# Gate pieces sent at slot 61 as 120 and 8 rows, the last tile in two sets of columns

## The chip, the cores and the metric

The kernel runs on the 8 cores of one Trainium2 chip, the same program on each, with no exchange between them. Each core has TensorE (matmuls; PE in the rows, PEld its weight loads), VectorE (DVE), ScalarE (ACT), GpSimd (POOL) and SyncE (SP), and 16 DMA engines for transfers between its memory (HBM) and the on-chip SBUF. The time is the device time of the slowest core in microseconds. Three runs of the kernel before took 428.81, 428.88 and 430.53 us, median 428.88.

## What is computed

One layer of a diffusion backbone over 512 tokens of width 1024: a token mixer (gated MLP beside attention), then a product-key expert retrieval, with modulation vectors computed from a conditioning vector `c`. Only the end of it matters here:

```python
gt2 = silu(c) @ w_mod[:, 5*D:6*D] + b_mod[5*D:6*D]      # the gate, one row of 1024
hx2 = modulate(rms_norm(x, g_pre2), sh2, sc2)
q   = hx2 @ w_pq                                         # picks 16 experts for each of 4 pairs of heads
y   = sum_k gw[t, k] * gelu(u_exp[idx[t, k]] . hx2[t]) * v_exp[idx[t, k]]
out = x + gt2 * rms_norm(y, g_post2)
```

All of it is in float32. The expert tables have 16384 rows of `u` and of `v`, each 1024 wide.

## The kernel before

Each core owns 64 tokens, which stand on 128 partitions: 64 tokens by two halves. In the expert stage each half has four of the eight heads with 16 experts each, so there are 64 slots (`SLOTS`, numbered from 0). In the other stages, a tile named `*_nat` holds [64 tokens x 1024 columns] as [128 x 512], the lower partitions columns 0 to 511, the upper ones 512 to 1023; `half_rows(h, b)` is the half h of PSUM bank b.

**The expert stage.** GpSimd sends an indirect DMA (a gather) for each slot n, which brings one row of `u` and `v` (8 KB) for each of 128 partitions into ring buffer n % 8 of `uv` (1 MB in all). VectorE makes the dot product (L1234) when the gather has landed, ScalarE its gelu (L919), VectorE a diagonal matrix from it (L1241), and TensorE multiplies that with the `v` half and adds to bank 6 (L720: four instructions per slot, since a float32 matmul is two instructions and there are two halves). A gather may be sent when the slot 8 before it has been used. Once the start is past, the order on the engines is written out by hand, as loops over n in each engine's block. After the slots in `UNREAD` (57 to 62) TensorE makes a matmul whose result nobody reads (L724).

**The weights.** They come on SyncE's queue as pieces of 1 MB, in the order `LOADS`, into the slots of `raw`; `piece_loaded` waits for one, `piece_used` counts those that TensorE has done with. `BEFORE` says which piece must be done with before a slot is written again.

**The gate.** `gt2` (1024 x 1024 weights, 4 MB) has the row tiles k = 0 to 7. `wide` computes it with the same result in all 64 rows: bias first, then for each k two matmuls, one per half. Pieces 0 and 1 (k = 0 to 3) are loaded early and used at slot 38 (`GATE_AT`). The rest is `late`: piece 2 (k = 4, 5; 1 MB) and pieces 3 and 4 (k = 6 and k = 7; 512 KB each). SyncE sends these when the gather of slot 62 has landed.

**The end.** When the matmuls of slot 63 are done, ScalarE squares y (L927), TensorE sums the squares (`y_sums`, L730), ScalarE takes the root (L765), VectorE the reciprocal (L1260). Beside this VectorE multiplies y by the gain (L1258), then by the gate (L1262, waits for all eight k's), then applies the root and adds x (L1263). SyncE and ScalarE each store one half of the output. In `wide("gt2", range(2, 5), silu_c, between=y_sums)` the sums stand behind the matmuls of k = 4.

Of the kernel before, what the change touches and what calls it, by code (L numbers as in the profile page):

```python
# [18 lines left out]
ALU = mybir.AluOpType  # L19
# [3 lines left out]
P = 128  # L23
# [30 lines left out]
COLS = 32  # L54

# [6 lines left out]
UNREAD = range(SLOTS - 7, SLOTS - 1)  # L62
# [12 lines left out]
parts = lambda c: 1 if c in ("uk", "uv") else 4 if c in WIDE else 5 if c == "gt2" else 2  # L75
pieces = lambda *chunks: [(c, h) for c in chunks for h in range(parts(c))]
late = [("gt2", h) for h in range(2, 5)]
# [52 lines left out]
def layer(nc, inp, out):  # L130
    with ExitStack() as top:
        sems = {}

        def sem(name):
            if name not in sems:
                sems[name] = top.enter_context(nc.semaphore(name))
            return sems[name]
# [116 lines left out]
        def st(n, i=1):  # L254
            return stat[:, n:n + i]
# [16 lines left out]
        def piece_loaded(eng, c, h):  # L272
            i = PIECE_AT[c, h]
            eng.wait_ge(w_in[SLOT_OF[i]], 16 * LOAD_OF[i])
# [5 lines left out]
        def proj_done(eng, c):  # L280

            eng.wait_ge(piece_used, PIECE_AT[c, parts(c) - 1] + 1)
# [18 lines left out]
        half_rows = lambda h, b: PS[h * OWN:(h + 1) * OWN, b, :]  # L301
        folded = lambda ap: ap.rearrange("p (n h t) -> p h n t", n=4, h=2)
# [6 lines left out]
        def _(sp):  # L309
            sp.dma_start(vecs[:, :], inp["vecs"]).then_inc(sem("vecs_in"), 16)  # L310
            for c, h in LOADS:
                i = PIECE_AT[c, h]
                if (c, h) == late[0]:

                    sp.wait_ge(uv_in[(SLOTS - 2) % N_UV], 16 * ((SLOTS - 2) // N_UV + 1))
# [6 lines left out]
                src = inp[c][h] if c != "gt2" or h < 3 else inp[c][3][:, (h - 3) * D:(h - 2) * D]  # L322
# [11 lines left out]
            sp.wait_ge(sem("out_done"), 1)  # L334
            sp.dma_start(out[:, 0:CH], y_out[0:OWN, :]).then_inc(sem("stored"), 16)
            sp.wait_ge(sem("stored"), 16)
# [38 lines left out]
        def _(pe):  # L375
# [24 lines left out]
            def wide(c, quarters, tokens, between=None):  # L400

                b = PROJ.index(c) % 2
                for q in quarters:
                    if q == 0:
                        stack_free(c)
                        if c in ROW_OF:
                            spread_rows(c, b, stop=False)
                    piece_loaded(pe, c, q)
                    w = loaded(c, q).rearrange("p (k n) -> p k n", k=2)
                    ks = range(2 * q, 2 * q + 2) if c != "gt2" or q < 3 else [q + 3]  # L410
                    for k in ks:
                        for h in range(2):
                            last = nc.tensor.matmul(half_rows(h, b), tokens[:, k, 0:OWN] if c != "gt2" else tokens[:, k, 0:1].to_broadcast([P, OWN]), w[:, k - ks[0], h * CH:(h + 1) * CH], start=k == 0 and c not in ROW_OF, stop=k == KD - 1)  # L413
                        if between and k == 2 * quarters[0]:
                            between()
                    last.then_inc(piece_used, 1)

# [289 lines left out]
            for n in range(SLOTS):  # L707
# [6 lines left out]
                if n == GATE_AT:  # L714
                    spread("g_post2")
                    wide("gt2", (0, 1), silu_c)
# [16 lines left out]
            wide("gt2", range(2, 5), silu_c, between=y_sums)  # L733

        @block.scalar
        def _(act):
# [193 lines left out]
            act.wait_ge(sem("out_done"), 1)  # L930
            act.dma_start(out[:, CH:D], y_out[OWN:P, :]).then_inc(sem("stored_act"), 16)
            act.wait_ge(sem("stored_act"), 16)

        @block.vector
        def _(dve):
# [325 lines left out]
            proj_done(dve, "gt2")  # L1261
            chain(nc.vector.tensor_tensor(z[:, :], stack_bank("gt2"), z[:, :], ALU.mult))  # L1262
            nc.vector.scalar_tensor_tensor(out=y_out[:, :], in0=z[:, :], scalar=st(S_YR), in1=x1_nat[:, :], op0=ALU.mult, op1=ALU.add).then_inc(sem("out_done"), 1)  # L1263
# [81 lines left out]
```

## Time and profile before

| | |
|---|---|
| median of 3 runs | 428.88 us |
| the profiled execution | 428.64 us |
| its span on the slowest core (4) | 426.7 us |
| spans of the eight cores | 421.7 to 426.7 us |
| TensorE busy | 313.3 us, 73% |
| VectorE busy | 186.0 us, 44% |
| moved by DMA | 138.8 MB, 325 GB/s over the span |

The span is the time from the first to the last instruction of a core; 1.9 us of the execution's time lie outside it. The DMA engines are busy to 90% and more in all of 40 equal slices but the first and the last two. The granted clock is TensorE's, 1.00 being 2.4 GHz and 0.50 being 1.2 GHz.

### The profile page before, as it was taken

To read this page: it belongs to the slowest core of one execution; us is meant where nothing else is said; L and a number is where in the kernel's file an instruction comes from. 1 tells how busy PE (TensorE), PEld (TensorE's weight loads), DVE (VectorE), ACT (ScalarE), POOL (GpSimd) and SP (SyncE) were. 2 spreads that over 40 slices of the span, in tenths; PEclk is the share of its full clock that TensorE was granted. 3 is DMA by queue.
4 is the path that set the end of the run, shared out by engine and by line. 5 is a ranking of instruction groups with operands and counts; after the bars stand their busy time and mean duration, and the time that the engine had idled before them with its cause. 6 is when DMAs were issued, how large, how long until landed. Compare 5 with 4: busy or idle time off the path is not lost.

```text
span 426.7 us, 3580 instructions; the slowest of 8 cores (421.7 to 426.7 us)
## 1 busy us (share of the span) xinstructions
PE 313.3 (73%) x1266; PEld 116.5 (27%) x1266; DVE 186.0 (44%) x451; ACT 77.7 (18%) x182; POOL 86.0 (20%) x77
## 2 busy tenths in 40 slices
PE   1769899999999995868119656776565794666875
PEld 0258666633344221223102210221011120010211
DVE  0074634222330121034459568644885354444551
ACT  1023214151341100012302210300030000000020
POOL 1030000000000000001503543434434424443100
PEclk9999999999999998789657675865556578555597
DMA  8999999999999999999999999999999999999963
GB/s 222 335 340 342 319 342 336 339 323 351 344 329 348 343 344 339 326 344 341 334 351 343 342 341 323 340 338 333 334 346 345 334 305 333 339 340 341 346 188 109
DMA packets 20452, 138.82 MB, mean 325 GB/s; under 512 B 2561, under 2 KB 3009, under 8 KB 4306
## 3 DMA queue, kind: packets, MB, share of 16 engines
q1 hardware_dynamic: 10992, 71.28, 49.8%
q0 software_dynamic: 9216, 67.11, 46.1%
q8 instruction: 10, 0.16, 0.2%
q10 hardware_dynamic: 226, 0.20, 0.1%
q14 instruction: 8, 0.07, 0.1%
HBM read 138.32 MB, written 0.26 MB: 325 GB/s over the span
## 4 chain that ended last, share of the span: by engine, by line
DMA 48%; PE 39%; DVE 6%; issue 4%; ACT 1%; SPq 0%; POOL 0%; DVEq 0%; ACTq 0%; POOLq 0%
DMA uv<-in_experts,idx 37%; PE PS L413 10%; PE PS L389 7%; DMA raw<-in_o 7%; PE PS L720 4%; PE PS L482 4%; DMA raw<-in_mod 3%; DMA raw<-in_gt 2%; PE PS L600 2%; PE PS L599 2%; PE PS L460 1%; PE PS L440 1%; PE PS L641 1%; DVE wkv L299 1%; PE PS L530 1%
## 5 line engine op out<-in xcount | busy, mean ns | idle before, releaser
L720 PE MATMUL PS<-uv,diag 128*64 128x512 f32 x256 | 104.3, 914 | 76.9 <-DVE diag L1241 76.8
L371 POOL DMA_INDIRECT uv<-in_experts,idx x64 | 80.5, 1257 | 262.3 <-DVE idx L1144 147.9
L1234 DVE SCALAR_TENSOR_TENSOR uv<-uv,h2n 128x1024 f32<-128x1024 f32 x64 | 78.5, 1227 | 80.9 <-DMA uv<-in_experts,idx 80.5
L720 PEld LDWEIGHTS PS<-uv,diag 128*64 128x64 f32 x256 | 17.7, 180 | 154.1 <-DVE diag L1241 133.0
L919 ACT ACTIVATE dots<-dots 128x1 f32<-128x1 f32 x64 | 12.9, 202 | 170.8 <-DVE uv L1234 170.6
L389 PE MATMUL PS<-raw,silu_c 128*32 128x512 f32 x160 | 23.5, 691 | 14.3 <-DMA raw<-in_mod 14.3
L1241 DVE TENSOR_SCALAR diag<-stacked_i,dots,gate_w 128x64 f32<-128x64 f32 x64 | 20.0, 312 | 3.2 <-ACT dots L919 3.2
L482 PE MATMUL PS<-wkv,xT_all 128*128 128x192 f32 x96 | 18.4, 351 | 3.2 <-DVE wkv L299 3.2
L389 PE MATMUL PS<-raw,h2T 128*64 128x512 f32 x64 | 18.7, 735 | 0.8 <-ACTq L762 0.8
L482 PEld LDWEIGHTS PS<-wkv,xT_all 128*128 128x128 f32 x96 | 17.0, 206 | 6.5 <-DMA xT_all<-in_xT_all 4.8
L413 PE MATMUL PS<-raw,hT 128*64 128x512 f32 x72 | 16.5, 598 | 0.0
L1086 DVE TENSOR_TENSOR stk<-PS,rows_in 128x512 f32<-128x512 f32 x6 | 4.1, 691 | 19.6 <-PE PS L389 19.5
L413 PE MATMUL PS<-raw,silu_c 128*64 128x512 f32 x32 | 10.8, 835 | 2.1 <-DMA raw<-in_gt 2.1
L1040 DVE TENSOR_REDUCE top_s<-PS 128x1 f32<-128x768 f32 x4 | 3.8, 958 | 17.8 <-PE PS L600 17.8
L969 DVE TENSOR_REDUCE ssum<-sq 128x128 f32<-128x1024 f32 x6 | 11.3, 1907 | 0.6 <-ACT sq L778 0.4
L389 PE MATMUL PS<-raw,hT 128*128 128x512 f32 x24 | 11.1, 605 | 0.0
L389 PEld LDWEIGHTS PS<-raw,silu_c 128*32 128x32 f32 x160 | 4.0, 115 | 25.2 <-issue 18.7
L943 DVE TENSOR_TENSOR modT<-PS,vecs 128x8 f32<-128x8 f32 x4 | 0.7, 164 | 22.1 <-PE PS L460 22.1
L389 PEld LDWEIGHTS PS<-raw,h2T 128*64 128x64 f32 x64 | 5.6, 174 | 13.5 <-issue 12.4
L748 ACT COPY stk<-PS 128x512 f32<-128x512 f32 x8 | 4.7, 586 | 25.0 <-PE PS L389 25.0
L1114 DVE TENSOR_TENSOR spare<-PS,gt_nat 128x512 f32<-128x512 f32 x1 | 0.7, 692 | 16.4 <-ACT squares_out L870 16.4
L299 POOL TENSOR_TENSOR wkv<-raw,a 128x768 f32<-128x768 f32 x2 | 3.6, 1820 | 20.8 <-DVEq L960 20.8
(249 smaller groups left out, 342.5 us busy)
## 6 DMA issues: line engine op xcount, KB each, us to landing
raw<-in_mod SPq DMA_DIRECT2D x20, 1024.0 KB, 21.3
raw<-in_pq SPq DMA_DIRECT2D x8, 1024.0 KB, 34.7
raw<-in_ga SPq DMA_DIRECT2D x4, 1024.0 KB, 23.8
xT_all<-in_xT_all SPq DMA_DIRECT2D x3, 1024.0 KB, 29.9
raw<-in_v SPq DMA_DIRECT2D x3, 1024.0 KB, 18.8
raw<-in_u SPq DMA_DIRECT2D x3, 1024.0 KB, 17.6
raw<-in_pa SPq DMA_DIRECT2D x3, 1024.0 KB, 21.4
raw<-in_o SPq DMA_DIRECT2D x3, 1024.0 KB, 27.5
```

The costliest lines, as they stand in the source:

```text
L299: return engine.tensor_tensor(wkv[:, v, rows, :], w, a1[:, rows, v:v + 1].to_broadcast([P, HALF, KV]), ALU.mult)
L371: nc.gpsimd.indirect_dma_start(out=uv[:, n % N_UV, :], out_offset=None, in_=inp["experts"], in_offset=bass.IndirectOffsetOnAxis(ap=idx[:, ...
L389: last = nc.tensor.matmul(stack_bank(c)[rows, :], columns[:, k, 0:width], w[:, k - h * HALF, :], start=k < groups, stop=k >= KD - groups)
L413: last = nc.tensor.matmul(half_rows(h, b), tokens[:, k, 0:OWN] if c != "gt2" else tokens[:, k, 0:1].to_broadcast([P, OWN]), w[:, k - ks[0] ...
L482: last = nc.tensor.matmul(kv_bank(t // 2)[:, t % 2, :], xT_all[:, t // 2, k, t % 2 * P:(t % 2 + 1) * P], wkv[:, int(t >= NXT), k, :], star ...
L599: nc.tensor.matmul(PS[:, b + n, 0:k1 - k0], q, ckvT[:, k0:k1], start=True, stop=False)
L600: last = nc.tensor.matmul(PS[:, b + n, 0:k1 - k0], qr, krT[0:ROPE, k0:k1], start=False, stop=True)
L720: last = nc.tensor.matmul(half_rows(h, 6), diag[:, n % 8, :], uv[:, n % N_UV, D + h * CH:D + (h + 1) * CH], start=n == 0, stop=n == SLOTS - 1)
L919: nc.scalar.activation(dots[:, n:n + 1], dots[:, n:n + 1], ACT.Gelu_apprx_tanh).then_inc(sem("acts_set"), 1)
L969: nc.vector.tensor_reduce(ssum[:, t * P:(t + 1) * P], sq[t % 2][:, :, :].rearrange("p k t -> p t k"), AX.X, ALU.add).then_inc(sem("ssum_se ...
L1234: nc.vector.scalar_tensor_tensor(out=u, in0=u, scalar=1.0, in1=h2n[:, :], op0=ALU.mult, op1=ALU.mult, accum_out=dots[:, n:n + 1]).then_inc ...
L1241: nc.vector.tensor_scalar(diag[:, n % 8, :], stacked_i[:, :], dots[:, n:n + 1], gate_w[:, n:n + 1], ALU.mult, ALU.mult).then_inc(sem("diag ...
```

## The change

SyncE sends the late gate pieces when the gather of slot 61 has landed, no longer at that of slot 62. Each is sent by two DMAs, one for partitions 0 to 119 and one for the last 8, on a semaphore of its own that counts to 32. The tile k = 7 is now two pieces, 4 and 5, of 512 columns each: set n = 0 has the first 256 columns of both halves of the output, set n = 1 the last 256 (`GATE_COLS`; the host lays the columns out for it). `gate(q)` takes the place of `wide` for `gt2`: the gate stands in two banks, one for each set, and each matmul has 256 columns. `y_sums` comes ahead of all the late pieces. VectorE finishes set 0 and then set 1, and each set is stored on its own. `UNREAD` reaches to slot 63.

```diff
@@ -59,7 +62,7 @@
 STACK_AFTER, TURN_AFTER, QUERY_AFTER, SCORE_AFTER, READ_AFTER = 3, 4, 6, 7, 9
 CHOOSE_AT, CHOOSE_STEPS, SOFT_STEP = {1: 1, 2: 12, 3: 27}, 7, 4
 GATE_AT = 38
-UNREAD = range(SLOTS - 7, SLOTS - 1)
+UNREAD = range(SLOTS - 7, SLOTS)
 
 
 C_BMOD, C_C, C_PRE1, C_GQ, C_GKV, C_SGU, C_END = 0, 16, 32, 40, 42, 43, 51
@@ -72,9 +75,10 @@
 
 ORDER = ["mod2", "mod3", "mod0", "mod1", "latent", "v0", "uq", "uk", "v1", "u", "ga", "mod8", "gb", "mod9", "pa", "mod4", "mod5", "pb", "mod6", "mod7", "o", "pq0", "pq1", "pq2", "pq3", "gt2"]
 WIDE = ("u", "ga", "gb", "pa", "pb", "o")
-parts = lambda c: 1 if c in ("uk", "uv") else 4 if c in WIDE else 5 if c == "gt2" else 2
+parts = lambda c: 1 if c in ("uk", "uv") else 4 if c in WIDE else 6 if c == "gt2" else 2
 pieces = lambda *chunks: [(c, h) for c in chunks for h in range(parts(c))]
-late = [("gt2", h) for h in range(2, 5)]
+late = [("gt2", h) for h in range(2, 6)]
+GATE_COLS = {0: (0, 2 * D), 1: (0, 2 * D), 2: (0, 2 * D), 3: (0, D), 4: (D, D + CH), 5: (D + CH, 2 * D)}
 
 
 USED = pieces(*ORDER[:ORDER.index("mod7")]) + [("mod7", 0)] + pieces("o") + [("mod7", 1)] + pieces("pq0", "pq1", "pq2", "pq3", "gt2")
@@ -397,23 +414,37 @@
                     turn(between)
                 half(c, 1, tokens, OWN)
 
-            def wide(c, quarters, tokens, between=None):
+            def wide(c, quarters, tokens):
 
                 b = PROJ.index(c) % 2
                 for q in quarters:
                     if q == 0:
                         stack_free(c)
-                        if c in ROW_OF:
-                            spread_rows(c, b, stop=False)
                     piece_loaded(pe, c, q)
                     w = loaded(c, q).rearrange("p (k n) -> p k n", k=2)
-                    ks = range(2 * q, 2 * q + 2) if c != "gt2" or q < 3 else [q + 3]
+                    ks = range(2 * q, 2 * q + 2)
                     for k in ks:
                         for h in range(2):
-                            last = nc.tensor.matmul(half_rows(h, b), tokens[:, k, 0:OWN] if c != "gt2" else tokens[:, k, 0:1].to_broadcast([P, OWN]), w[:, k - ks[0], h * CH:(h + 1) * CH], start=k == 0 and c not in ROW_OF, stop=k == KD - 1)
-                        if between and k == 2 * quarters[0]:
-                            between()
+                            last = nc.tensor.matmul(half_rows(h, b), tokens[:, k, 0:OWN], w[:, k - ks[0], h * CH:(h + 1) * CH], start=k == 0, stop=k == KD - 1)
                     last.then_inc(piece_used, 1)
+
+            def gate(q):
+
+
+
+                if q == 0:
+                    stack_free("gt2")
+                    stack_taken(pe, "pq3")
+                    for n in range(2):
+                        for h in range(2):
+                            nc.tensor.matmul(gate_half(h, n), ident[0:ROWS, ROW_OF["gt2"] + h:ROW_OF["gt2"] + h + 1].to_broadcast([ROWS, OWN]), rows_in[0:ROWS, n * COL:(n + 1) * COL], start=True, stop=False)
+                piece_loaded(pe, "gt2", q)
+                for k in (range(2 * q, 2 * q + 2) if q < 3 else (6,) if q == 3 else (7,)):
+                    for n in range(2) if q < 4 else (q - 4,):
+                        for h in range(2):
+                            at = k % 2 * D + h * CH + n * COL if q < 4 else h * COL
+                            last = nc.tensor.matmul(gate_half(h, n), silu_c[:, k, 0:1].to_broadcast([P, OWN]), loaded("gt2", q)[:, at:at + COL], start=False, stop=k == KD - 1)
+                last.then_inc(piece_used, 1)
 
             def mod(c, between=None):
                 half(c, 0, silu_c, COLS)
@@ -312,14 +321,21 @@
                 i = PIECE_AT[c, h]
                 if (c, h) == late[0]:
 
-                    sp.wait_ge(uv_in[(SLOTS - 2) % N_UV], 16 * ((SLOTS - 2) // N_UV + 1))
+                    sp.wait_ge(uv_in[(SLOTS - 3) % N_UV], 16 * ((SLOTS - 3) // N_UV + 1))
+                if (c, h) in late:
+
+                    a, b = GATE_COLS[h]
+                    sp.wait_ge(piece_used, BEFORE[i] + 1)
+                    for rows in (slice(0, FEW), slice(FEW, P)):
+                        sp.dma_start(loaded(c, h)[rows, 0:b - a], inp[c][min(h, 3)][rows, a:b]).then_inc(sem(f"gate_in{h}"), 16)
+                    continue
                 if BEFORE[i] is not None:
 
                     sp.wait_ge(piece_used, BEFORE[i] + 1)
                 elif SLOT_OF[i] == N_RAW + 3:
 
                     sp.wait_ge(sem("kv_full"), NKT)
-                src = inp[c][h] if c != "gt2" or h < 3 else inp[c][3][:, (h - 3) * D:(h - 2) * D]
+                src = inp[c][h]
                 sp.dma_start(loaded(c, h)[:, 0:src.shape[1]], src).then_inc(w_in[SLOT_OF[i]], 16)
                 if h == 1 and c in ("latent", "mod0", "mod1"):
                     for g in [("latent", "mod0", "mod1").index(c)]:
@@ -730,7 +762,9 @@
                     last = nc.tensor.matmul(half_rows(h, 4)[:, 0:1], stacked_i[:, :], st(S_Y), start=True, stop=True)
                 last.then_inc(sem("y_ssq"), 1)
 
-            wide("gt2", range(2, 5), silu_c, between=y_sums)
+            y_sums()
+            for q in range(2, 6):
+                gate(q)
 
         @block.scalar
         def _(act):
@@ -1258,9 +1293,11 @@
             chain(nc.vector.tensor_tensor(z[:, :], bank(6), g2_nat[:, :], ALU.mult))
             dve.wait_ge(sem("y_root"), 1)
             chain(nc.vector.reciprocal(st(S_YR), st(S_YR)))
-            proj_done(dve, "gt2")
-            chain(nc.vector.tensor_tensor(z[:, :], stack_bank("gt2"), z[:, :], ALU.mult))
-            nc.vector.scalar_tensor_tensor(out=y_out[:, :], in0=z[:, :], scalar=st(S_YR), in1=x1_nat[:, :], op0=ALU.mult, op1=ALU.add).then_inc(sem("out_done"), 1)
+            for n in range(2):
+                mine = slice(n * COL, (n + 1) * COL)
+                dve.wait_ge(piece_used, PIECE_AT["gt2", 4 + n] + 1)
+                chain(nc.vector.tensor_tensor(z[:, mine], gate_bank(n), z[:, mine], ALU.mult))
+                nc.vector.scalar_tensor_tensor(out=y_out[:, mine], in0=z[:, mine], scalar=st(S_YR), in1=x1_nat[:, mine], op0=ALU.mult, op1=ALU.add).then_inc(sem("out_done"), 1)
 
 
 def rope_tables(order):
@@ -1305,6 +1342,7 @@
     for name, w in (("u", w_in[:, 0:OFF_V]), ("ga", w_in[:, OFF_GA:OFF_GB]), ("gb", w_in[:, OFF_GB:]), ("pa", np.asarray(w_pa)[0]), ("pb", np.asarray(w_pb)[0]),
                     ("o", np.asarray(w_o)[0]), ("gt2", w_mod[:, 5 * D:6 * D])):
         shared[name] = np.ascontiguousarray(w.reshape(4, 2, P, D).transpose(0, 2, 1, 3).reshape(4, P, 2 * D))
+    shared["gt2"][3, :, D:] = shared["gt2"][3, :, D:].reshape(P, 2, 2, COL).transpose(0, 2, 1, 3).reshape(P, D)
     shared["latent"] = in_pieces(w_in[:, OFF_Q:OFF_GA])
     heads = w_uq.reshape(Q_RANK, HEADS, NOPE + ROPE)
     by_kind = np.concatenate([heads[:, :, :NOPE].reshape(Q_RANK, -1), heads[:, :, NOPE:].reshape(Q_RANK, -1)], axis=1)
```

**The order on SyncE**, the last rows of its queue. Before (`gt2` pieces, then the output):

```order
L323 DMA raw<-in_gt2 128x2048 x2
L323 DMA raw<-in_pq2 128x2048 x2
L323 DMA raw<-in_pq3 128x2048 x2
L323 DMA raw<-in_gt2 128x2048
L323 DMA raw<-in_gt2 128x1024 x2
L335 DMA out_0<-y_out_95 64x512
```

Now, with the same names:

```order
L339 DMA raw<-in_pq3 128x2048 x2
L330 DMA raw<-in_gt2 120x2048
L330 DMA raw<-in_gt2 8x2048
L330 DMA raw<-in_gt2 120x1024
L330 DMA raw<-in_gt2 8x1024
L330 DMA raw<-in_gt2 120x512
L330 DMA raw<-in_gt2 8x512
L330 DMA raw<-in_gt2 120x512
L330 DMA raw<-in_gt2 8x512
L352 DMA out_0<-y_out_95 64x256 x2
```

The three late transfers have become eight and the store two; nothing ahead of them moved.

**The order on TensorE**, its last rows, from the fillers of slot 61 on (`x_nat,ones` are the fillers, `uv,diag` the slots, `stat,stacked_i` the sums of squares, `raw,silu_c` the gate). Before:

```order
L724 MATMUL PS<-x_nat,ones 64x512 x2
L720 MATMUL PS<-uv_49,diag_83 64x512 x2
L724 MATMUL PS<-x_nat,ones 64x512 x2
L720 MATMUL PS<-uv_49,diag_83 64x512 x2
L413 MATMUL PS<-raw,silu_c 64x512 x2
L730 MATMUL PS<-stat,stacked_i 64x1 x2
L413 MATMUL PS<-raw,silu_c 64x512 x6
```

Now:

```order
L756 MATMUL PS<-x_nat,ones 64x512 x2
L752 MATMUL PS<-uv_49,diag_83 64x512 x2
L756 MATMUL PS<-x_nat,ones 64x512 x2
L752 MATMUL PS<-uv_49,diag_83 64x512 x2
L756 MATMUL PS<-x_nat,ones 64x512 x2
L762 MATMUL PS<-stat,stacked_i 64x1 x2
L446 MATMUL PS<-raw,silu_c 64x256 x16
```

A filler pair has come in behind slot 63, the two matmuls of k = 4 have gone behind the sums, and the eight late matmuls of 512 columns are sixteen of 256.

**The order on VectorE**, its last rows. Before:

```order
L1258 TENSOR_TENSOR z_73<-PS,g2_nat_74 128x512
L1260 RECIPROCAL stat<-stat 128x1
L1262 TENSOR_TENSOR z_73<-PS,z_73 128x512
L1263 SCALAR_TENSOR_TENSOR y_out_95<-z_73,stat,x1_nat_76 128x512
L131 UNCONDITIONAL_BRANCH
```

Now:

```order
L1293 TENSOR_TENSOR z_73<-PS,g2_nat_74 128x512
L1295 RECIPROCAL stat<-stat 128x1
L1299 TENSOR_TENSOR z_73<-PS,z_73 128x256
L1300 SCALAR_TENSOR_TENSOR y_out_95<-z_73,stat,x1_nat_76 128x256
L1299 TENSOR_TENSOR z_73<-PS,z_73 128x256
L1300 SCALAR_TENSOR_TENSOR y_out_95<-z_73,stat,x1_nat_76 128x256
```

The two instructions that finish the output have become two for each set of columns.

## Rows read from the trace of the kernel before

**Rows 1.** List of cores: span and mean granted clock.

```profile
core 4: 426.7 us, clock 0.797
```

**Rows 2.** Chain that ended last, core 4: start us, us, what.

```profile
391.65 17.34 DMA uv<-in_experts,idx
...
409.00 7.45 DMA raw<-in_gt
```

**Rows 3.** Timeline of core 4, its tail: start us, us, engine, line, operation [idle before].

```profile
406.12 1.22 DVE L1234 SCALAR_TENSOR_TENSOR uv<-uv,h2n 128x1024 f32<-128x1024 f32 x1 [0.89 <-DMA uv<-in_experts,idx]
...
409.00 1.28 SPq L323 DMA_DIRECT2D raw<-in_gt  x3
...
411.50 1.23 DVE L1234 SCALAR_TENSOR_TENSOR uv<-uv,h2n 128x1024 f32<-128x1024 f32 x1 [0.66 <-DMA uv<-in_experts,idx]
...
413.37 1.08 PE L720 MATMUL PS<-uv,diag 128*64 128x512 f32 x4 [0.55 <-DVE diag L1241]
...
416.50 1.08 PE L413 MATMUL PS<-raw,silu_c 128*64 128x512 f32 x4 [2.05 <-DMA raw<-in_gt]
...
417.50 4.47 PE L413 MATMUL PS<-raw,silu_c 128*64 128x512 f32 x12
...
423.59 0.52 SPq L335 DMA_DIRECT2D out<-y_out  x1
```

**Rows 4.** Windows of core 4: us; five engines busy; granted clock, DMA share, GB/s.

```profile
408.72:410.22 1.50, 1.39 (x8) 0.21 (x4) 1.21 (x2) 0.00 (x0) 0.00 (x0) 1.00 0.06 27
...
411.12:411.72 0.60, 0.60 (x4) 0.14 (x2) 0.22 (x1) 0.00 (x0) 0.00 (x0) 1.00 0.58 164
...
418.00:419.00 1.00, 1.00 (x4) 0.24 (x2) 0.16 (x1) 0.00 (x0) 0.00 (x0) 0.50 0.51 205
```

**Rows 5.** Timeline of core 1, its tail.

```profile
409.39 1.23 DVE L1234 SCALAR_TENSOR_TENSOR uv<-uv,h2n 128x1024 f32<-128x1024 f32 x1 [0.67 <-DMA uv<-in_experts,idx]
...
413.13 0.28 PE L730 MATMUL PS<-stat,stacked_i 128*64 128x1 f32 x4
...
413.27 1.06 PE L413 MATMUL PS<-raw,silu_c 128*64 128x512 f32 x4
...
415.77 1.08 PE L413 MATMUL PS<-raw,silu_c 128*64 128x512 f32 x4 [0.16 <-DMA raw<-in_gt]
416.97 0.69 DVE L1262 TENSOR_TENSOR z<-PS,z 128x512 f32<-128x512 f32 x1 [2.90 <-PE PS L413]
```

**Rows 6.** Timeline of core 7: issue of the gate pieces, matmuls on the last.

```profile
408.21 2.62 SPq L323 DMA_DIRECT2D raw<-in_gt  x3
...
418.50 1.08 PE L413 MATMUL PS<-raw,silu_c 128*64 128x512 f32 x4 [0.17 <-DMA raw<-in_gt]
```

**Rows 7.** Timeline of core 2: dot products 61 and 63, issue of the gate pieces.

```profile
403.73 1.23 DVE L1234 SCALAR_TENSOR_TENSOR uv<-uv,h2n 128x1024 f32<-128x1024 f32 x1 [1.29 <-DMA uv<-in_experts,idx]
...
407.49 3.26 SPq L323 DMA_DIRECT2D raw<-in_gt  x3
...
409.89 1.23 DVE L1234 SCALAR_TENSOR_TENSOR uv<-uv,h2n 128x1024 f32<-128x1024 f32 x1 [0.58 <-DMA uv<-in_experts,idx]
```

**Rows 8.** Instructions of 256 columns, core 4: those of line 530, a group of VectorE.

```profile
L530 PE MATMUL PS<-raw,hT x16: 379/379/430, 58.9 to 62.2; 128*64 128x256 f32 x16
...
L978 DVE TENSOR_TENSOR zc<-PS,stat 128x256 f32<-128x256 f32 x3 | 1.3, 425 | 0.1
```

**Rows 9.** Windows of core 2, as in group 4.

```profile
408.73:409.03 0.30, 0.00 (x0) 0.00 (x0) 0.03 (x2) 0.20 (x1) 0.00 (x0) 0.81 0.13 55
409.03:409.33 0.30, 0.00 (x0) 0.00 (x0) 0.29 (x1) 0.00 (x0) 0.00 (x0) 0.81 0.07 27
```

**Rows 10.** DMA queues of core 4 from 201 to 213 us: q1 SyncE's, q0 gathers.

```profile
q1 hardware_dynamic: 341, 2.45, 58.5%
q0 software_dynamic: 210, 1.58, 41.3%
```

**Rows 11.** Window of core 1, as in group 4.

```profile
410.00:411.00 1.00, 0.71 (x4) 0.00 (x0) 0.73 (x3) 0.32 (x2) 0.00 (x0) 1.00 0.99 410
```

More of the change, by code:

```diff
@@ L54 @@
 COLS = 32
+FEW = 120
+GATE_SIGNALS = 32
+COL = CH // 2
 PRODUCT_AT = {2: 2, 16: 3}
@@ L273, in piece_loaded @@
             i = PIECE_AT[c, h]
[L274 removed]
+            if (c, h) in late:
+                eng.wait_ge(sem(f"gate_in{h}"), GATE_SIGNALS)
+            else:
+                eng.wait_ge(w_in[SLOT_OF[i]], 16 * LOAD_OF[i])
         def loaded(c, h):
@@ L313, in _ @@
                 if (c, h) == late[0]:
-                    sp.wait_ge(uv_in[(SLOTS - 2) % N_UV], 16 * ((SLOTS - 2) // N_UV + 1))
+                    sp.wait_ge(uv_in[(SLOTS - 3) % N_UV], 16 * ((SLOTS - 3) // N_UV + 1))
+                if (c, h) in late:
+                    a, b = GATE_COLS[h]
[3 more added lines that the diff above has]
+                    continue
                 if BEFORE[i] is not None:
@@ L332, in _ @@
                     sp.dma_start(rows_in[0:ROWS, :], inp["rows"]).then_inc(sem("rows_in"), 16)
-            sp.wait_ge(sem("out_done"), 1)
-            sp.dma_start(out[:, 0:CH], y_out[0:OWN, :]).then_inc(sem("stored"), 16)
-            sp.wait_ge(sem("stored"), 16)
+            for n in range(2):
+                sp.wait_ge(sem("out_done"), n + 1)
+                sp.dma_start(out[:, n * COL:(n + 1) * COL], y_out[0:OWN, n * COL:(n + 1) * COL]).then_inc(sem("stored"), 16)
+            sp.wait_ge(sem("stored"), 32)
         @block.gpsimd
@@ L715, in _ @@
                     spread("g_post2")
-                    wide("gt2", (0, 1), silu_c)
+                    gate(0)
+                    gate(1)
                 pe.wait_ge(sem("diag_set"), n + 1)
@@ L929, in _ @@
             root(st(S_YR), PS[:, 4, 0:1], D, "y_root")
-            act.wait_ge(sem("out_done"), 1)
-            act.dma_start(out[:, CH:D], y_out[OWN:P, :]).then_inc(sem("stored_act"), 16)
-            act.wait_ge(sem("stored_act"), 16)
+            for n in range(2):
+                act.wait_ge(sem("out_done"), n + 1)
+                act.dma_start(out[:, CH + n * COL:CH + (n + 1) * COL], y_out[OWN:P, n * COL:(n + 1) * COL]).then_inc(sem("stored_act"), 16)
+            act.wait_ge(sem("stored_act"), 32)
         @block.vector
@@ L1260, in _ @@
             chain(nc.vector.reciprocal(st(S_YR), st(S_YR)))
-            proj_done(dve, "gt2")
-            chain(nc.vector.tensor_tensor(z[:, :], stack_bank("gt2"), z[:, :], ALU.mult))
-            nc.vector.scalar_tensor_tensor(out=y_out[:, :], in0=z[:, :], scalar=st(S_YR), in1=x1_nat[:, :], op0=ALU.mult, op1=ALU.add).then_inc(sem("out_done"), 1)
+            for n in range(2):
+                mine = slice(n * COL, (n + 1) * COL)
+                dve.wait_ge(piece_used, PIECE_AT["gt2", 4 + n] + 1)
+                chain(nc.vector.tensor_tensor(z[:, mine], gate_bank(n), z[:, mine], ALU.mult))
+                nc.vector.scalar_tensor_tensor(out=y_out[:, mine], in0=z[:, mine], scalar=st(S_YR), in1=x1_nat[:, mine], op0=ALU.mult, op1=ALU.add).then_inc(sem("out_done"), 1)
 def rope_tables(order):
```

2 lines of the change are left out of this document (added).

## Prediction

> **What bounds the kernel now.** I read the list of cores first: core 4 is the slowest, 426.7 us [rows 1]. The change touches only the last tenth of the run and one place in the middle, so next comes the chain of work that ended last. On core 4 it is the expert gathers until 409.00, then a gate transfer of 7.45 us, then gate matmuls [rows 2]. The timeline gives the handover in detail [rows 3]: the dot product of slot 61 starts at 406.12 (its gather has landed), SyncE sends three gate pieces at 409.00, when the gather of slot 62 lands, the dot product of slot 63 starts at 411.50, its matmuls at 413.37. They are over at 414.45, and TensorE then waits until 416.50 for the first gate piece. The other twelve gate instructions begin at 417.50 and take 4.47, and SyncE issues the store at 423.59. From there to the end of the span are 3.1 us.
>
> Two stalls can be read there. From 408.72 to 410.22 the share of the 16 DMA engines is 0.06, which is one engine out of sixteen: the last gathers are finished by one laggard, and fifteen engines lie idle. The gate pieces, issued at 409.00, show up in the share only from about 411.12, 2.1 us after the issue [rows 4]. The second stall is the clock. After the wait of 2 us the granted clock goes from 1.00 to 0.50 (2.4 to 1.2 GHz), as it stands from 418.00 on [rows 4], and the gate matmuls run at half speed. Core 1, whose pieces came with shorter waits, shows the tail at the full clock: 409.39 dot product 63, 413.13 sums of squares, 413.27 the next gate matmul, the last k at 415.77, and the multiplication that waits for it at 416.97 [rows 5].
>
> **The change, part by part.**
>
> *Sending at slot 61.* On core 4 the issue moves from 409.00 to 406.12, by 2.9 us. Before, the first piece was there 7.5 us after the issue [rows 3], and on core 7 the matmul on the last piece began 10.3 us after it, the longest that I found [rows 6]. With the new issue the first would be there by 413.6 and the last by 416.4 on core 4.
>
> *Eight DMAs for three.* Three issues took 1.28 us on core 4 and 3.26 on core 2 [rows 3, 7], so 0.43 to 1.09 each. Eight take 3.4 to 8.7 us; no row shows an issue of 120 or 8 rows, and these are the nearest. At the upper end the eighth leaves at 414.8 and lands some 2 us later, at 417. Only the two stores stand behind them on SyncE, and these are due at 420.
>
> *The gate matmuls stand behind the sums of squares.* Before, the first k of the late pieces stood ahead of them. Now all four k's (4 to 7) come behind. The sums start 3.74 us after dot product 63 [rows 5], so at 415.24 on core 4 if the gather lands as before, and the gate at 415.38. A group of four 512-column instructions takes 1.08 [rows 3]. In 256 columns, sixteen instructions of a single half start between 58.9 and 62.2, 0.22 apart [rows 8]; four of 512 in a row would be 1.7, and since they take 1.08 the two halves run side by side: 0.86 per k and 0.2 of tail. Cutting into 256 columns keeps the columns per k, so I take 0.86. If weight loads came to bind, no pair would be cheaper than two single ones, 1.72 per k; L530 loads weights at every 0.22, so I choose 0.86. From the first gate matmul to the DVE that waits for the last: three times 0.86 and 1.20 (416.97 less 415.77, rows of core 1) are 3.8, so 419.2 in place of 422.1. The due times of the pieces are then 415.4 for the first and about 418.6 for the last. The pieces have 1.5 to 2 us to spare, and TensorE, no longer the transfers, sets the end.
>
> *Filler matmuls after slot 63.* They follow the slot's own at 413.37 + 0.86 = 414.2 and are over by 415.1, ahead of 415.24: no cost at the full clock. At half clock they would hold the sums back by some 0.7 us. Together with the end of the wait they close the gap of 2 us behind which the clock fell, so I take the clock that the core had before it.
>
> *Two sets of columns.* DVE takes 425 ns for 256 columns out of PSUM [rows 8], 690 for 512: two small ones cost more than a large one. Set 0 is ready 0.43 before set 1, each set needs about 0.95 (0.43 and an estimated 0.49, with gaps), so the end is 0.43 before plus 1.9 and some 0.1, against 1.5 in one piece: a gain of nothing to 0.1. Only at half clock, where the sets are 0.86 apart, does it bring 0.4. The second store is issued about when the one store would be (its own issue of 0.52, [rows 3], is shorter than the distance between the sets). I put both at zero.
>
> *The first four k's at slot 38* are cut in the same way. TensorE waits there for diagonals in every slot, so this is hidden; uncovered it would be well under 1 us.
>
> *What it does to the gathers.* This is the price I can't read. All of the tail now hangs on the gather of slot 63, so a delay D of it is paid in full. Lower bound 0: the laggard engine is left alone and the others have finished. Upper bound: an engine with gather work left must share. On core 2 slot 61 lands at 403.73, so gate data flows from 405.8; the share is 0.13 (two engines) up to 409.03 and 0.07 (the laggard) after it [rows 9]. The second slowest engine has thus 3.2 us of gather left. Where both queues had work, from 201 to 213 us, the gathers had 41.3% and the weights 58.5% of the engines' time [rows 10]: a fair share, so what is left takes up to twice as long, until 412.2, and with the 0.6 us or so from the last data (409.33) to the landing (409.89, [rows 7, 9]) 412.8. D is 0 to 2.9 on core 2. On core 4 gate data starts at 408.2, half a microsecond before the laggard is alone: 0 to 0.5, if the laggard is spared. I take 0.9 to 1.0 for core 2 and 0.3 for core 4. The Trainium skill ("DMA: Bandwidth & Descriptors", Queues, rings and completion order) says that each engine takes turns between its queues packet by packet; that speaks against this change, and by it alone D on core 2 would be at its upper end. What these rows show of the shares agrees with it.
>
> **Sum.** Core 4: 423.59 becomes 420.7 (419.2 and 1.5), the span 423.8, with D 424.1. Core 2, at its clock of 0.81 [rows 9]: 409.89 and 3.9 to the sums, 0.1, four k's of 1.06 with the tail 4.6, DVE 1.5, store to end 3.1, makes 423.1; with D 424.0, and 426.0 at its upper bound. I take 424.2 for the slowest core, 2.5 less than 426.7. The profiled execution took 428.64 with this span; the median of the three runs is 428.88, so I expect 426.4 us.
>
> **Rivals.**
>
> 1. *The split spares no laggard.* Nothing in the trace shows on which engines 120 or 8 rows go. If the slow engine gets gate rows, it has the end of slot 62 and all of slot 63 to do when gate data starts at 408.2 on core 4, 2.7 us (up to 410.9, 0.6 ahead of the landing), and takes twice that: D 2.7, span 426.6, time 429: no change. For it: transfers of 128 rows put all sixteen engines to work, at a share of 0.99 [rows 11]. Against it: 120 does divide by fifteen. The Trainium skill (same page, Why a DMA increments its semaphore by 16 and not by 1) has the engine count as the largest divisor up to 16, on the lowest engines, so fifteen for 120 rows: by that D is near 0 for the last engine. It also says (Latency and other measured facts) that engine 7 is usually slow as well as 15; that one would get gate rows, and D would lie between. No row of before can show either.
> 2. *The clock falls anyway.* At 0.50 from the sums on, the gate takes 6.9 in place of 3.4 on core 4 and DVE gives 0.4 back: 426.9 with D 0.3 is 427.2, time 429.3: no change. For it: core 4 fell there before. Against it: it had stood still for 2 us first, and core 1, whose gaps are all well below that, kept groups of 1.06 to 1.08 to the end [rows 5].
> 3. *Slower: the gate rows go ahead of the gathers.* An engine gets 9 rows of 16 KB, 147 KB, at 25.6 GB/s (the 410 GB/s of core 1 in a slice with only gate rows in flight [rows 11], over 16 engines) 5.8 us. If these passed ahead of the gather rows, D would be 5.8, span 429.6, time 431.8. It decides from D = 2.9 on (no change) and makes the kernel slower by over 0.5% from 5.0. Against it: the shares of 41.3 and 58.5% [rows 10].
> 4. *The pieces still come last.* Smaller transfers, more of them, and a D of nothing: if the last is there 12.5 us after the issue or later, the transfers bind again. At 15 us the gain is gone.
>
> **How the numbers follow.** 0.5% of 428.88 is 2.1 us, about what a measurement tells from no change. Forecast 0.58 (425.0 to 427.2; 0.53 of it faster by over 2.1, 0.05 short of it), rival 1 0.18 (same), rival 2 0.11 (0.09 same, 0.02 slower with a D above 2), rival 3 0.08 (0.07 slower, 0.01 same), rival 4 0.05 (0.03 slower, 0.02 same). Faster 0.53, same 0.35, slower 0.12. The range reaches down to D = 0 with the stores and DVE a little cheaper, 424.7, and up to rivals 1 and 2, 429.3.
>
> **What would show it.** The first gate issue lies within 0.1 us of the start of dot product 61. The distance of dot products 62 and 63 stays 2.5 us (forecast) or grows to 5 (rival 1), more in rival 3; from 61 to 63 it was 5.4 on core 4 and 6.2 on core 2. The gate matmuls start 0.1 after the sums without a wait for a DMA (rival 4: with one), at a granted clock that does not fall (rival 2). From dot product 63 to the store's last issue it is 9.2 us at the full clock. I am wrong above all if the slowest core's gather 63 is late by more than 2 us.

## The result: slower by 1.1%, not faster

On the same chip the changed kernel took 433.53 us (median of 7 runs), the kernel before 428.81 us: a ratio of 1.0114, 95% interval 1.0090 to 1.0138. Forecast were 426.4 us, between 424.7 and 429.3. One of the seven runs of the changed kernel was in a slower state of the chip (446.35 us) and is not in the ratio; the other six took 432.43 to 434.78.

The list of cores of the changed kernel (span, mean granted clock) has every core slower than the slowest of before or level with it ([rows 1]):

```profile
core 0: 431.5 us, clock 0.781
core 1: 428.2 us, clock 0.808
core 2: 428.8 us, clock 0.788
core 3: 431.4 us, clock 0.793
core 4: 429.7 us, clock 0.793
core 5: 429.7 us, clock 0.813
core 6: 429.8 us, clock 0.796
core 7: 426.8 us, clock 0.799
```

The chain that ended last, on core 0 (start us, us, what), shows where the time is:

```profile
395.24 22.91 DMA uv<-in_experts,idx
...
420.05 1.97 PE PS L752 x4
422.02 1.70 PE PS L756 x4
423.73 0.11 PE PS L762 x3
423.84 3.15 PE PS L446 x28
```

Before, the chain went from the gathers at 409.00 to a gate transfer ([rows 2]). That transfer has left the chain, as forecast. But the gathers now hold it until 418.15, and behind them come the matmuls of slot 63 (L752) and the new filler (L756), both at half clock, ahead of the sums (L762). The timeline of core 0 from dot product 61 on answers to [rows 3]:

```profile
406.64 4.56 SPq L330 DMA_DIRECT2D raw<-in_gt  x8
406.64 1.23 DVE L1269 SCALAR_TENSOR_TENSOR uv<-uv,h2n 128x1024 f32<-128x1024 f32 x1 [1.26 <-DMA uv<-in_experts,idx]
...
410.70 1.23 DVE L1269 SCALAR_TENSOR_TENSOR uv<-uv,h2n 128x1024 f32<-128x1024 f32 x1 [2.23 <-DMA uv<-in_experts,idx]
...
412.57 1.08 PE L752 MATMUL PS<-uv,diag 128*64 128x512 f32 x4 [2.12 <-DVE diag L1276]
...
413.48 1.84 PE L756 MATMUL PS<-x_nat,ones 128*64 128x512 f32 x4
...
418.18 1.23 DVE L1269 SCALAR_TENSOR_TENSOR uv<-uv,h2n 128x1024 f32<-128x1024 f32 x1 [5.66 <-DMA uv<-in_experts,idx]
...
420.05 1.97 PE L752 MATMUL PS<-uv,diag 128*64 128x512 f32 x4 [4.73 <-DVE diag L1276]
...
423.70 3.69 PE L446 MATMUL PS<-raw,silu_c 128*64 128x256 f32 x32
...
427.94 0.42 DVE L1299 TENSOR_TENSOR z<-PS,z 128x256 f32<-128x256 f32 x1
428.05 1.32 SPq L352 DMA_DIRECT2D out<-y_out  x2
```

Dot products 62 and 63 are 7.48 us apart. Over the eight cores it is 6.60 to 7.80, mean 7.21; before it was 2.39 to 2.55, mean 2.48. The distance of 61 and 62 did not grow (mean 3.14, before 3.17). All gate pieces are there when the sums are done: the gate's 32 instructions run through without a wait. The bill from the slowest core of before to the slowest now: dot product 63 at 418.18 for 411.50, 6.7 us later. From there to the issue of the last store 10.7 us for 12.1, and from that to the end of the span 2.6 for 3.1, a gain of 1.9. Together 4.8 us, the difference of the spans.

The DMA queues of core 0 from 412 to 414 us (packets, MB, share of 16 engines) show what happens to the last gather:

```profile
q1 hardware_dynamic: 57, 0.40, 92.4%
q0 software_dynamic: 2, 0.02, 3.6%
```

SyncE's queue q1 moves 57 packets, most of them of 8 KB, and the gather queue q0 two in two microseconds. Before, on core 4 from 409 to 411, the gathers had the engines to themselves:

```profile
q0 software_dynamic: 6, 0.05, 5.8%
```

Six packets in the same time, and 5.8% of sixteen engines over 2 us are 1.86 us, so 0.31 us for each: one engine at work. Now it takes turns between its last gather rows and gate rows; the second group of experiments shows that it is this engine. And the gate rows are slow: 0.40 MB in 2 us are 200 GB/s at a share of 0.92, where core 1 had 410 before at 0.99 ([rows 11]). On one of sixteen engines 200 GB/s are 0.65 us for 8 KB; with 0.31 to 0.58 for the gather's own row that is the one gather packet per microsecond that the queue shows.

### The profile page after: what moved, and what is told of

It is laid out like the page before. It is cut to its first block, busy times and chain, and to the rows that moved or that the text cites. A ratio compares the mean times of both kernels' runs of the same rounds, so it can differ in the third digit from the quotient of the medians.

```text
span 431.5 us, 3670 instructions; the slowest of 8 cores (426.8 to 431.5 us)
## 1 busy us (share of the span) xinstructions
PE 320.6 (74%) x1306; PEld 121.5 (28%) x1306; DVE 185.8 (43%) x453; ACT 77.7 (18%) x182; POOL 83.2 (19%) x77
## 3 DMA queue, kind: packets, MB, share of 16 engines
q0 software_dynamic: 9216, 67.11, 45.9%
## 4 chain that ended last, share of the span: by engine, by line
DMA 44%; PE 40%; DVE 6%; issue 5%; POOL 2%; ACT 1%; SPq 0%; DVEq 0%; POOLq 0%; ACTq 0%
DMA uv<-in_experts,idx 35%; PE PS L406 8%; PE PS L428 8%; DMA raw<-in_o 6%; PE PS L752 4%; PE PS L513 4%; DMA raw<-in_mod 3%; PE PS L446 2%; POOL uv L388 2%; PE PS L631 2%; PE PS L630 2%; PE PS L491 1%; PE PS L672 1%; DVE wkv L306 1%; PE PS L471 1%
## 5 line engine op out<-in xcount | busy, mean ns | idle before, releaser
L752 PE MATMUL PS<-uv,diag 128*64 128x512 f32 x256 | 106.2, 929 | 78.9 <-DVE diag L1276 78.9
L388 POOL DMA_INDIRECT uv<-in_experts,idx x64 | 77.7, 1213 | 262.4 <-DVE idx L1179 147.1
L752 PEld LDWEIGHTS PS<-uv,diag 128*64 128x64 f32 x256 | 17.8, 182 | 158.2 <-DVE diag L1276 136.8
L406 PE MATMUL PS<-raw,silu_c 128*32 128x512 f32 x160 | 24.9, 733 | 12.3 <-DMA raw<-in_mod 12.3
L513 PE MATMUL PS<-wkv,xT_all 128*128 128x192 f32 x96 | 19.5, 365 | 3.2 <-DVE wkv L306 3.2
L513 PEld LDWEIGHTS PS<-wkv,xT_all 128*128 128x128 f32 x96 | 18.1, 216 | 7.1 <-issue 7.1
L446 PE MATMUL PS<-raw,silu_c 128*64 128x256 f32 x64 | 9.9, 480 | 0.0
L756 PE MATMUL PS<-x_nat,ones 128*64 128x512 f32 x28 | 9.8, 787 | 0.0
L428 PE MATMUL PS<-raw,mT 128*64 128x512 f32 x24 | 7.5, 785 | 0.7 <-DMA raw<-in_o 0.7
```

Source lines behind the costliest of these rows:

```text
L388: nc.gpsimd.indirect_dma_start(out=uv[:, n % N_UV, :], out_offset=None, in_=inp["experts"], in_offset=bass.IndirectOffsetOnAxis(ap=idx[:, ...
L406: last = nc.tensor.matmul(stack_bank(c)[rows, :], columns[:, k, 0:width], w[:, k - h * HALF, :], start=k < groups, stop=k >= KD - groups)
L446: last = nc.tensor.matmul(gate_half(h, n), silu_c[:, k, 0:1].to_broadcast([P, OWN]), loaded("gt2", q)[:, at:at + COL], start=False, stop=k ...
L513: last = nc.tensor.matmul(kv_bank(t // 2)[:, t % 2, :], xT_all[:, t // 2, k, t % 2 * P:(t % 2 + 1) * P], wkv[:, int(t >= NXT), k, :], star ...
L752: last = nc.tensor.matmul(half_rows(h, 6), diag[:, n % 8, :], uv[:, n % N_UV, D + h * CH:D + (h + 1) * CH], start=n == 0, stop=n == SLOTS - 1)
L756: nc.tensor.matmul(half_rows(h, 7), ones[:, 0:OWN], x_nat[:, :], start=True, stop=True)
```

## The experiments

Times are ratios to the kernel before, run on the same chip. "Distance" is that of dot products 62 and 63. There are thirteen experiments. Each diff shows the line that matters; the count to which the pieces' semaphores go is changed to fit the number of transfers, and only the first group and the fourth have enough runs for an interval.

**1. Undo the split, the early sending, both; and send early alone.** Four kernels in one session.

```diff
-                    for rows in (slice(0, FEW), slice(FEW, P)):
+                    for rows in (slice(0, P),):
```

> The changed kernel with each late gate piece in one DMA of 128 rows again; still sent at slot 61. Theory S (the split): the DMAs of 120 rows move their rows at half the rate (200 GB/s while they run, against 410 in the kernel before), so gate rows lie in the way of the last gather twice as long; undone, the gate queue runs above 350 GB/s, the distance of dot products 62 and 63 goes from 6.6-7.8 us to 3-5, and the time to 427-430 us. Theory E (early sending): whatever is sent at slot 61 shares the slow engine with the last gather; the distance stays at 6.5-8 us and the time at 432-434.

Measured: 1.0021 (1.0002 to 1.0040). Distance 4.35 to 6.32, mean 5.16. The gate queue reaches 336 to 385 GB/s in its best microsecond beside the last gather.

```diff
-                    sp.wait_ge(uv_in[(SLOTS - 3) % N_UV], 16 * ((SLOTS - 3) // N_UV + 1))
+                    sp.wait_ge(uv_in[(SLOTS - 2) % N_UV], 16 * ((SLOTS - 2) // N_UV + 1))
```

> The changed kernel with the gate pieces sent at the landing of slot 62 again, split in 120 and 8 rows. Theory S: distance of dot products 62 and 63 is 2.5 us as before, but the gate takes 10 us at 200 GB/s, so that the matmuls wait for the last pieces: the last gate matmul 14 us after the issue instead of 10, time 430-432. Theory E: distance 2.5 us, pieces as fast as in the kernel before (last one within 10 us of its issue), time 426-427.5.

Measured: 1.0047 (1.0024 to 1.0070). Distance 2.39 to 3.15. TensorE waits for the first piece on every core, up to 3.05 us.

Both edits together:

> Both undone: whole rows, sent at slot 62; what is left are the sums ahead of the gate, the filler after slot 63, and the two sets of columns. Both theories: distance 2.5 us, gate above 350 GB/s for most of its time, last piece 9-10 us after the issue, the clock does not fall for want of the idle 2 us: 425.5-428 us, at least not slower than the kernel before.

Measured: 0.9960 (0.9937 to 0.9983). Distance 2.40 to 2.78, and hardly a wait for a piece. This is the first version that beats the kernel before.

And the kernel before with `SLOTS - 3` in that wait:

> The kernel before with one edit: the three late gate pieces go at slot 61. Theory S: distance of dot products 62 and 63 3-5 us, first pieces there before the last gather, time 427-430. Theory E: distance 6.5-8 us, time 431-434.

Measured: 1.0045 (1.0024 to 1.0066). Distance 3.95 to 5.64, mean 4.74.

What follows: both parts cost, each by itself. Sending early costs 0.6% in the one kernel (1.0021 against 0.9960) and 0.5% in the other (1.0045 against 1), the split 0.9% in either place (1.0114 against 1.0021, where 1.0114 is from another session, and 1.0047 against 0.9960). The other edits gain 0.4%. Neither theory was right alone. Theory S named the larger cost and missed that whole rows sent early still stretch the distance to 5.2 us.

The rates stand in the queue row of one microsecond, some 3 us after the issue, while the first piece with its rows of 8 KB is under way. A packet is counted where it starts, so a share can pass 100%. Whole rows at slot 62, core 0, from 409.1:

```profile
q1 hardware_dynamic: 58, 0.45, 108.4%
```

The split at slot 62, core 0, from 409.8, with no gather in flight any more:

```profile
q1 hardware_dynamic: 30, 0.25, 107.8%
```

At the same full share of the engines 450 and 250 GB/s: the engines are as busy, the packets take nearly twice as long. This holds for rows of 8 KB; the two later pieces of the kernel before, uncut but with rows of 4 KB, also fell to 200 GB/s at a full share (core 3, from 411.49):

```profile
q1 hardware_dynamic: 48, 0.20, 102.9%
```

**2. Which engines carry 120 rows, and which is the slow one.** Pieces cut so that they would take other numbers of engines, sent at slot 61.

```diff
-                    for rows in (slice(0, FEW), slice(FEW, P)):
+                    for rows in (slice(0, 119), slice(119, 126), slice(126, 128)):
```

> The changed kernel, sent at slot 61, each piece cut in 119, 7 and 2 rows. Only the distance of dot products 62 and 63 and the share are of interest. If a transfer runs on as many engines as the largest divisor up to 16 of its rows, this uses seven engines: with no gathers left, a share near 7/16 = 0.44. Theory A (the gather is held on the engine that it shares with gate rows, and the slow engine is none of the first seven): distance 2.5-3.5 us. Theory B (gate traffic in general holds it, through memory or ports): distance 5 us or more, as with 16 engines (4.3-6.3) or 120 rows (6.6-7.8). The gate itself is late, since seven engines carry it: time 433-440 under both.

Measured: distance 3.30 to 4.76, mean 3.93; one execution, 428.88 us against 426.07. The windows of core 0 with only gate rows in flight (the last two columns are DMA share and GB/s):

```profile
411.00:412.00 1.00, 0.00 (x0) 0.00 (x0) 0.98 (x2) 0.00 (x0) 0.00 (x0) 1.00 0.42 172
412.00:413.00 1.00, 0.38 (x2) 0.20 (x4) 0.32 (x1) 0.97 (x2) 0.00 (x0) 1.00 0.42 172
```

Then 121 and 7 rows, `(slice(0, 121), slice(121, 128))`:

> As the run before, but 121 and 7 rows: eleven engines by the same rule, share near 0.69. Under theory A with a slow engine among numbers 7 to 10: distance 6 us or more. Under theory A with the slow engine above number 10 alone: 2.5-3.5 us, and then the 120 rows of the change, which leave out only the sixteenth, point at one of 11 to 14. Theory B: 5 us or more.

Measured: distance 5.40 to 7.55, mean 6.37; 434.01 us. The window of core 0:

```profile
413.00:414.00 1.00, 0.00 (x0) 0.00 (x0) 0.87 (x1) 0.00 (x0) 0.00 (x0) 1.00 0.72 213
```

The shares of 0.42 and 0.72 are 7/16 and 11/16 within the scatter of a window. The Trainium skill ("DMA: Bandwidth & Descriptors", Why a DMA increments its semaphore by 16 and not by 1) gives the number of engines as the largest divisor up to 16 of the rows, and puts them on the lowest numbers. Its count agrees with these traces; the numbers themselves stand in no trace here.

So the change did leave one engine out. That did not help, and the packets of the gather queue q0 say why. Left alone, the last engine of the kernel before moved its rows without a break (core 4, 409.29 to 411.14; one engine busy all the time is 6.25% of sixteen):

```profile
q0 software_dynamic: 7, 0.05, 6.3%
```

In the changed kernel the last one was busy with gather rows for little more than half of the time (core 0, 411.57 to 416.70), with gaps of 0.49 to 0.66 us between its rows, about the length of a gate packet:

```profile
q0 software_dynamic: 6, 0.04, 3.4%
```

With 119 rows on core 2 it had hardly a break again (407.11 to 409.88), but a row took up to 0.61 us in place of 0.31:

```profile
q0 software_dynamic: 10, 0.06, 6.4%
```

A second sign is the packet of 4 bytes with which each engine closes its part of a gather (9216 packets for 64 gathers of 128 rows). In the kernel before it starts as the last row ends, on all eight cores. In the changed kernel it comes 0.48 to 0.77 us after the last row, on all eight, and a gate packet fills the gap. With 121 rows it comes 0.35 to 0.56 us after, on all eight; with 119 rows at once on six cores, and 0.35 and 0.36 us after on cores 0 and 3. So the engine that finishes last carried gate rows on every core of the changed kernel.

Was it the one that was behind anyway, or one that the gate rows made late? On core 3 fifteen engines had closed the last gather by 411.55, 0.7 us after the first gate row, and five rows of the sixteenth start at 412.69 and later. That engine was behind before the gate came: it is the laggard, and it was not spared. On the other cores the same is likely, not shown. Which number it has is not settled. By the rule above it is none of the first seven on cores 2 and 7 of the run with 119 rows, where it alone was late and free of gate rows, and one of the first seven on core 3 of that run. The same page of the Trainium skill (Latency and other measured facts) names numbers 7 and 15 as usually slow. Cores 2 and 7 would agree with either, core 3 agrees with neither.

The distances go with it: 3.9 us with gate rows on seven engines, 6.4 with eleven. Even the six cores of the first run are at 3.30 to 4.09 and not at 2.5, which theory A would not have: some of the cost is not a matter of which engine. The two runs also differ in rate per engine (172 GB/s over 7 are 25 each, 213 over 11 are 19), so the jump holds both effects. Each is one execution.

**3. Why the rate is low.** Three kernels with the sending at slot 62, one profiled execution each. First 112 and 16 rows, `(slice(0, 112), slice(112, 128))`:

> Rate of the gate transfers alone: the changed kernel, sent at slot 62, pieces cut in 112 and 16 rows, both multiples of 16, so all sixteen engines take part. If the low rate of the 120-row transfers (200-260 GB/s) comes from how a transfer that is not of 128 rows lays its rows on the engines (seven or eight rows one after another, so that the engines meet at the same ports), it is low here too, under 300 GB/s in the first 3 us; if it comes from leaving out one engine, it is above 350 GB/s as in the runs with whole rows.

Measured: 250, 360 and 310 GB/s in three successive microseconds on core 0, 340, 280 and 240 on core 4. Between the two expectations, nearer to whole rows; 426.01 us against 426.07. So a cut alone does not halve the rate.

Then the split of the change with its source padded (the early pieces are read without the zeros):

```diff
+    shared["gt2"] = np.concatenate([shared["gt2"], np.zeros((4, P, D), np.float32)], axis=2)
```

> The cause of the 120-row transfers' low rate: split in 120 and 8 rows, sent at slot 62, with the rows of the gate weights 12 KB apart in HBM instead of 8 KB (4 KB of zeros behind each), destination unchanged. If the rate is lost on the HBM side (eight rows of 8 KB are 64 KB, so that the engines walk in equal power-of-two steps), the gate queue reaches over 350 GB/s in its first 2-3 us. If it is lost on the SBUF side, it stays at 190-300 GB/s.

Measured: 190 to 290 GB/s in the first three full microseconds on four cores, as unpadded (190 to 300); from 409.2 on core 1:

```profile
q1 hardware_dynamic: 32, 0.26, 97.8%
```

The distance of the rows in HBM is not the cause. The last one cuts in 64 and 64 rows, `(slice(0, 64), slice(64, P))`:

> The changed kernel, sent at slot 62, each piece in 64 and 64 rows: sixteen engines, four rows each. If the low rate of the 120-row transfers comes from engines that write at the same SBUF ports at the same time (64 partitions reach only one half of the ports), it must appear here too although no engine is left out: 200-300 GB/s in the first 2-3 us, with a share near 1. If it has to do with an odd number of engines or rows, these transfers run above 380 GB/s as whole rows do (400-450).

Measured: 180 to 310 GB/s in the first three full microseconds on five cores, at shares of 0.8 to 1.2; from 408.5 on core 1:

```profile
q1 hardware_dynamic: 43, 0.23, 105.9%
```

Sixteen engines by the share, and the same low rate, so leaving an engine out is not its cause. What it has in common with 120 rows is where the rows go. The Trainium skill ("SBUF — State Buffer", Door 1: The DMA port swizzle) gives SBUF 16 ports, chosen by bits of the partition number: partitions 0 to 63 reach only eight of them. By that map, eight rows in a row for each of fifteen engines put, at any one time, all engines on eight ports as well, if all walk through their rows in order and in step. The rates agree with it in size, 190 to 300 GB/s for 410 to 450. That the ports are the cause, and that the engines walk in that order, is argued, not shown: seventeen rows per engine (119) kept 25 GB/s for each, so pairs of engines at one port do not always halve the rate.

**4. What brings the 0.4%.** Filler and sums first in the kernel before, with one set of columns:

```diff
-UNREAD = range(SLOTS - 7, SLOTS - 1)
+UNREAD = range(SLOTS - 7, SLOTS)
...
-            wide("gt2", range(2, 5), silu_c, between=y_sums)
+            y_sums()
+            wide("gt2", range(2, 5), silu_c)
```

> The kernel before with the filler after slot 63 and the sums of squares ahead of all late gate matmuls; whole pieces at slot 62, one set of columns. Against the run with whole rows at slot 62 (0.4% faster) it lacks only the two sets of columns and the piece of k = 7 in two. Theory: the gain is from the clock and the order, the column sets bring nothing to 0.1 us: 0.3-0.5% faster than the kernel before. Rival: the column sets bring the gain, then this is within 0.15% of the kernel before.

Measured: 0.9998 (0.9981 to 1.0016). This is what the rival in the expectation asked for. Three more in one session: the best version, this one, and the filler alone.

> The run with whole rows at slot 62 once more, on one chip with the next: 0.3-0.5% faster than the kernel before if the first measurement (0.4%) holds.

Measured: 0.9968 (0.9950 to 0.9987).

> The kernel before with filler and sums first, one set of columns, beside the run above. If the two sets of columns bring the gain (they let the matmuls and VectorE finish the first half while the last piece is under way), this stays within 0.2% of the kernel before and 0.2-0.4% behind the run above. If order and filler bring it, the two agree within 0.1%.

Measured: 0.9984 (0.9968 to 1.0001).

> The kernel before with the filler after slot 63 alone. If the idle 2 us ahead of the gate made the clock fall, the last matmuls run at full clock on more cores: up to 0.3% faster. If not, within 0.1% of the kernel before.

Measured: 0.9992 (0.9977 to 1.0007).

Whole rows at slot 62 is faster twice. Filler and sums first can't be told from the kernel before; the two sets of columns seem to bring most of the rest, but 0.9968 and 0.9984 have intervals that overlap. The traces say where it can come from. In the second run of the kernel with one set, on core 6, the gate starts at 413.45, and the result is there at 418.68:

```profile
413.45 3.63 PE L413 MATMUL PS<-raw,silu_c 128*64 128x512 f32 x16
...
417.20 0.69 DVE L1263 TENSOR_TENSOR z<-PS,z 128x512 f32<-128x512 f32 x1 [2.95 <-PE PS L413]
417.93 0.75 DVE L1264 SCALAR_TENSOR_TENSOR y_out<-z,stat,x_nat 128x512 f32<-128x512 f32 x1
418.71 0.52 SPq L335 DMA_DIRECT2D out<-y_out  x1
```

That is 5.23 us. With two sets and no wait, on core 0 at slot 62, the gate starts at 412.75 and the second multiplication at 416.95, so the second result is there at 417.88, after 5.13, 0.1 less. The store of half the size adds another 0.4 to 0.5 (3.1 us from its issue to the span's end for one set, 2.6 to 2.7 for two). Where the last piece comes last, as on cores 4 to 7 of the first run with one set, a piece of half the width leaves less work behind it.

## Why the prediction was wrong, point by point

**The step that failed** is the price D: "I take 0.9 to 1.0 for core 2 and 0.3 for core 4". Measured, as the growth of the distance: 4.8 us on core 2, 4.1 on core 4, 4.7 in the mean (7.21 less 2.48). Even the upper bounds, 2.9 on core 2 and 0.5 on core 4, were too low. Three things were wrong in it.

- *The slow engine was taken to be spared.* On core 4 the bound of 0.5 rested on that, on core 2 the bound of 2.9. The closing packets show gate rows on the engine that finished last, on all eight cores, and on core 3 it is the laggard itself. Rival 1, which I gave 0.18, put D at 2.7 for this case, by taking turns. With whole rows at slot 61 the mean distance grew by 2.7 (5.16 less 2.48), so its mechanism is there. The equal size is partly luck: it was worked out for core 4, where the growth was 1.9, and the cores run from 1.9 to 3.9. I had read "one engine out of sixteen" in the share and inferred from 120 = 15 x 8 that it was the one left out. A share tells how many, not which. The Trainium skill's page had named engine 7 beside 15, and the prediction cites that; it deserved more weight than it got.
- *Gate rows were taken to move at the old rate.* Taking turns doubles the time of what is left if a packet of the other queue takes as long as one's own. The 120-row packets took nearly twice as long, and so did the gather's own rows beside them (0.48 to 0.59 us for the last five on core 0, 0.31 before). The split took D from 2.7 to 4.7, and no rival had it. Under "Eight DMAs for three" I wrote that no row shows an issue of 120 rows, and priced the issue; the transfer needed the same caution.
- *The end of the landing was taken to keep its length*, "the 0.6 us or so from the last data" on core 2. By the packets the last row ended 0.31 to 0.49 us ahead of the dot product before, and 1.13 to 1.49 ahead of it now, of which the closing packet's turn is 0.48 to 0.77. In the mean this is 1.0 of the 4.7 us.

**The tail.** Predicted 9.2 us from dot product 63 to the last store's issue, measured 10.7 on core 0. The sums came 5.34 after the dot product in place of 3.74: TensorE was granted 0.50, and slot 63 and the filler took 1.97 and 1.70. This is what the text put at half clock ("would hold the sums back by some 0.7 us"), with the slot's own matmuls on top. The clock had fallen before the long wait for slot 63: TensorE had stood still for 2.12 us ahead of slot 62's matmuls, ran those at the full clock (1.08), and the filler behind them already took 1.84. Through the wait and slot 63 the clock stayed there. Windows of core 0:

```profile
413.00:414.00 1.00, 1.00 (x6) 0.31 (x4) 0.00 (x0) 0.00 (x0) 0.00 (x0) 0.78 0.98 205
414.00:415.00 1.00, 1.00 (x4) 0.00 (x0) 0.00 (x0) 0.00 (x0) 0.00 (x0) 0.50 0.83 168
...
416.00:418.00 2.00, 0.00 (x0) 0.00 (x0) 0.00 (x0) 0.00 (x0) 0.00 (x0) 0.50 0.94 226
```

The gate itself then ran at 1.00 (3.69 us; forecast 3.4 and tail), so rival 2 did not come to pass on core 0. On cores 1 and 4, 4.33 and 4.75 us, it did in part.

**Right:** the issue at the start of dot product 61 (406.64 and 406.64); eight issues in 4.56 (forecast 3.4 to 8.7); no wait for a piece after the sums on any core, rival 4 out; 256 columns at half of 512 per instruction; the filler free at full clock; *sending early* indeed brought the pieces early, and that was worth nothing, since at slot 62 with the sums first they are in time already.

**Off in size:** *two sets of columns*, put at zero, are worth about half a microsecond by the traces (0.1 for VectorE, 0.4 for the store); the times, 0.9968 against 0.9984, allow it and do not prove it. I had priced the VectorE pair and left the store's size out.

**Rival 3** asked for a D of 5 by another way, gate rows passing ahead. The way was wrong, as the queue rows show gather packets getting their turn throughout; the size came out near it.

**Still open:** why a gather row takes up to 0.61 us on an engine without gate rows, why after it the dot product starts 0.57 to 1.07 us later in place of 0.31 to 0.49 (both with 119 rows, on the six cores), and in which order the engines walk through 120 rows.

## What to carry to other kernels

A transfer that nobody waits for yet is not free to send early while another, on which the end hangs, is still on its last packets: read the gap between the last two landings first, for that is what early traffic stretches. A cut in the partition dimension can change the rate of a transfer as well as its engines; time one such transfer alone before costing it at the rate of whole rows. When idle engines show in the share, it does not say which they are: put traffic on some of them, and look at the last packets of the other queue for gaps.

## What the runs showed of the hardware

- Gate transfers of 128 rows, with no gather left: some 400 to 450 GB/s in their best microseconds; of 120 and 8 rows 190 to 300 in the first three full microseconds; of 64 and 64 rows 180 to 310; padding the source did not change it. Rows of 4 KB, uncut, fell to 200 GB/s at a full share.
- From the issue on SyncE to the first gate data 0.9 us on cores 1, 3, 5 and 6 of the kernel before, 1.2 on core 7, 2.3 to 2.5 on cores 0, 2 and 4; 1.9 to 2.9 in the changed kernel. The laggard engine moved a gather row of 8 KB in 0.31 us when alone, and one in each microsecond when it took turns with the split gate rows.
- The gathers of slots 62 and 63 land 2.4 to 2.6 us apart in all cores of the kernel before, also on cores 1, 3, 5 and 6, where some 200 KB of gate rows had moved before the last gather row ended; those of 61 and 62 land 2.3 to 3.8 apart.
